# A streaming-encoder layer on eight cores: the causal convolution of each token group moved one step later, and three quarters of the input loaded through ScalarE's queue

## The edit

The convolution of group g moves from the end of step g into step g+1, behind the four z_v and the first z_b there (for group 3: into the feed-forward part, behind two gate_up). E1, which needs its result, follows directly, and two of the z_b then stand behind E1 where three stood before. ScalarE's evacuations of the convolution and VectorE's statistics move with it, and in group 3 F uses bank 0 where it used bank 4. The loads of x for groups 1 to 3 are issued by ScalarE and no longer by SyncE. In group 0 the gated rows of the third and fourth block get buffers of their own, the conversion of the spatial weights (v_wst) moves ahead of two gated blocks on VectorE, the tiles of group 1 are normalised earlier, and SyncE issues their four transposes ahead of both load_hs. The load of w_out waits for the load of hs of group 0.

```diff
--- before.py
+++ after.py
...
@@ -186,6 +187,12 @@
         def glu_of(g, k):
             return 4 * g + k
 
+        def staging(m):
+
+            if m in (2, 3):
+                return hst2[m - 2], s[f"d_hst{m}"], 16
+            return hst[m % 2], s[f"d_hst{m % 2}"], 16 * ((m - 4) // 2 + 2 if m >= 4 else 1)
+
         def ffn_chunk(p, g, c):
             return NG * OFFS[p] + PORTIONS[p] * g + c
...
-                sp.dma_start(out=xres[:, t, :], in_=x_v[:, t, :]).then_inc(s[f"d_x{t % 4}"], 16)
-
             def store_h(g, k):
                 m = glu_of(g, k)
                 lo = HALO + 512 * g
                 sp.wait_ge(s["v_glu"], m + 1)
-                sp.dma_start(out=h_d[128 * k:128 * k + 128, lo:lo + 512], in_=hst[m % 2]).then_inc(s[f"d_hst{m % 2}"], 16)
+                buf, done, _ = staging(m)
+                sp.dma_start(out=h_d[128 * k:128 * k + 128, lo:lo + 512], in_=buf).then_inc(done, 16)
 
             def load_hs(g, hf):
-                m = glu_of(g, 2 * hf + 1)
-                sp.wait_ge(s["d_hst0"], 16 * ((m + 2) // 2))
-                sp.wait_ge(s["d_hst1"], 16 * ((m + 1) // 2))
+                for k in (2 * hf, 2 * hf + 1):
+                    _, done, value = staging(glu_of(g, k))
+                    sp.wait_ge(done, value)
                 if g == 0:
                     sp.wait_ge(s["d_hsth"], 16)
...
             sp.wait_ge(s["d_wb0"], 16)
-            sp.wait_ge(s["a_sq1"], 4)
-            for k in range(4):
-                load_x(4 + k)
             sp.dma_start(out=wstf[:], in_=wst_d.rearrange("p (h i) -> p h i", h=4)).then_inc(s["d_wst"], 16)
...
@@ -265,24 +268,21 @@
             sp.wait_ge(s["v_gluh"], 1)
             sp.dma_start(out=h_d[:, 0:HALO].rearrange("(k c) t -> c k t", c=128),
                          in_=hsth.rearrange("p (k t) -> p k t", k=4)).then_inc(s["d_hsth"], 16)
+            transpose_tile(tile_of(4))
+            store_h(0, 2)
+            transpose_tile(tile_of(5))
+            store_h(0, 3)
+            transpose_tile(tile_of(6))
+            transpose_tile(tile_of(7))
             load_hs(0, 0)
-            store_h(0, 2)
-            transpose_tile(tile_of(4))
-            store_h(0, 3)
             load_hs(0, 1)
-            for t in range(5, 8):
-                transpose_tile(tile_of(t))
             for g in range(1, NG):
-                if g < NG - 1:
-                    for k in range(4):
-                        sp.wait_ge(s["a_sq1"], tile_of(4 * g + k) + 1)
-                        load_x(4 * g + 4 + k)
-                else:
+                if g == NG - 1:
                     sp.wait_ge(s["v_xs"], NT + 1)
                     sp.dma_start(out=grow[:], in_=rows_d[:, D:2 * D]).then_inc(s["d_g2"], 16)
-                    transpose_tile(1 + NT)
                 store_h(g, 0)
                 if g == NG - 1:
+                    transpose_tile(1 + NT)
                     transpose_tile(1 + NT + 1)
                 store_h(g, 1)
                 load_hs(g, 0)
...
@@ -378,15 +378,16 @@
             for i in range(NG):
                 for j in range(4):
                     v_rsqrt(4 * i + j)
+                if i == 1:
+                    for hf in range(2):
+                        gp.wait_ge(s[f"d_hs{hf}"], 64)
+                    gp.dma_start(out=wout_f[:], in_=wout_d).then_inc(s["d_wout"], 16)
                 if i >= 1:
                     for j in range(4):
                         c_rsqrt(4 * (i - 1) + j)
                 if i + 1 < NG:
                     for j in range(4):
                         x_rsqrt(1 + 4 * (i + 1) + j)
-                    if i == 0:
-                        gp.wait_ge(*dma_T(tile_of(7)))
-                        gp.dma_start(out=wout_f[:], in_=wout_d).then_inc(s["d_wout"], 16)
...
+                    z_b(i, 0)
+                    for k in range(4):
+                        conv(g, k)
                     for j in range(4):
                         stage_E1(g, j)
-                    for k in range(3):
-                        z_b(i, k)
+                    z_b(i, 1)
+                    z_b(i, 2)
                     for k in range(4):
                         stage_E2(g, k)
                     z_b(i, 3)
                 for h in range(4):
                     spatial(i, h)
                     z_u(i, h)
-                if i == 0:
-                    for j in range(4):
-                        conv(0, j)
-                else:
+                if i >= 1:
                     for j in range(4):
                         stage_F(g, j)
-                    for k in range(4):
-                        conv(i, k)
 
             g = NG - 1
             gate_up(0, 0)
             gate_up(0, 1)
+            for k in range(4):
+                conv(g, k)
+            gate_up(0, 2)
             for j in range(4):
                 stage_E1(g, j)
-            gate_up(0, 2)
             gate_up(0, 3)
+            gate_up(0, 4)
             for k in range(4):
                 stage_E2(g, k)
-            gate_up(0, 4)
             gate_up(1, 0)
             for j in range(4):
...
         def scalar_program(act):
             last_square = []
 
+            def load_x(g):
+
+                act.wait_ge(s["a_sq1"], tile_of(4 * g - 1) + 1)
+                for t in range(4 * g, 4 * g + 4):
+                    act.dma_start(out=xres[:, t, :], in_=x_v[:, t, :]).then_inc(s[f"d_x{t % 4}"], 16)
+
             def square(src, npart, out, done, count):
                 if last_square:
...
             act.wait_ge(s["d_cpk"], 16)
+            act.wait_ge(s["d_wb0"], 16)
+            load_x(1)
             for i in range(NG):
                 g = i - 1
+                if 1 <= i < NG - 1:
+                    load_x(i + 1)
                 for j in range(4):
                     gelu_v(4 * i + j)
                 if i == 0:
@@ -758,42 +773,44 @@
                         if k == 2:
                             act.wait_ge(s["p_zh"], 1)
                             act.activation(out=sigh, in_=bank(6, 128), func=AF.Tanh, scale=0.5).then_inc(s["a_thh"], 1)
+                            x_square(4)
                         tanh(glu_of(0, k), ZB_BANKS[k][0])
-                        if k >= 2:
-                            x_square(2 + k)
+                        if k == 2:
+                            x_square(5)
+                            x_square(6)
+                    x_square(7)
                 else:
-                    for k in range(3):
-                        tanh(glu_of(i, k), ZB_BANKS[k][0])
-                        if k < 2:
-                            c_normal(4 * g + 2 * k)
-                            c_normal(4 * g + 2 * k + 1)
+                    tanh(glu_of(i, 0), ZB_BANKS[0][0])
+                    for k in range(4):
+                        evacuate_conv(g, k)
+                    c_normal(4 * g)
+                    c_normal(4 * g + 1)
+                    tanh(glu_of(i, 1), ZB_BANKS[1][0])
+                    c_normal(4 * g + 2)
+                    c_normal(4 * g + 3)
+                    tanh(glu_of(i, 2), ZB_BANKS[2][0])
                     for k in range(4):
                         silu_conv(g, k)
                     tanh(glu_of(i, 3), ZB_BANKS[3][0])
                 for h in range(4):
                     gelu_u(i, h)
-                    if i == 0 and h < 2:
-                        x_square(6 + h)
-                    elif 1 <= i < NG - 1:
+                    if 1 <= i < NG - 1:
                         x_square(4 * (i + 1) + h)
-                if i == 0:
-                    for j in range(4):
-                        evacuate_conv(0, j)
-                else:
+                if i >= 1:
                     for j in range(4):
                         h_square(4 * g + j)
-                    for k in range(4):
-                        evacuate_conv(i, k)
             g = NG - 1
             silu(0, 0)
             silu(0, 1)
+            for k in range(4):
+                evacuate_conv(g, k)
+            silu(0, 2)
             for j in range(4):
                 c_normal(4 * g + j)
-            silu(0, 2)
             silu(0, 3)
+            silu(0, 4)
             for k in range(4):
                 silu_conv(g, k)
-            silu(0, 4)
             silu(1, 0)
             for j in range(4):
                 h_square(4 * g + j)
...
                 dve.wait_ge(s["p_zb"], 2 * m + 2)
-                if m >= 2:
-                    dve.wait_ge(s[f"d_hst{m % 2}"], 16 * (m // 2))
-                dve.scalar_tensor_tensor(out=hst[m % 2], in0=sig[m % 2], scalar=1.0, in1=bank(b), op0=ALU.add,
+                if m >= 4:
+                    _, done, value = staging(m)
+                    dve.wait_ge(done, value - 16)
+                dve.scalar_tensor_tensor(out=staging(m)[0], in0=sig[m % 2], scalar=1.0, in1=bank(b), op0=ALU.add,
                                          op1=ALU.mult).then_inc(s["v_glu"], 1)
 
...
                 if i == 0:
+                    dve.wait_ge(s["d_wst"], 16)
```

(45 more changed lines are left out.)

## The computation

```python
def conformer_conv_module(z, conv_w, conv_b, ln_g, ln_b):
    a, g = jnp.split(z, 2, axis=-1)
    h = a * jax.nn.sigmoid(g)
    h = lax.conv_general_dilated(h, conv_w[:, None, :], window_strides=(1,), padding=((CONV_WIDTH - 1, 0),),
        dimension_numbers=('NWC', 'WIO', 'NWC'), feature_group_count=B_WIDTH) + conv_b   # 31 taps, 512 channels
    return jax.nn.silu(layer_norm(h, ln_g, ln_b))

xn = rms_norm(h, norm1_g)
z = jnp.einsum('bsd,de->bse', xn, w_in)                  # 1024 -> 2048
y_a = gmlp_spatial_gating(z_a, ...)                      # u * (W_s LN(v) + b), blocks of 128 tokens
y_b = conformer_conv_module(z_b, ...)
h = h + jnp.einsum('bse,ed->bsd', concatenate([y_a, y_b]), w_out)
h = h + swiglu(rms_norm(h, norm2_g), w_gate, w_up, w_down)   # hidden 2816
return rms_norm(h, final_norm_g)
```

## The kernel as it stood

| | before |
|---|---|
| time, median of 3 | 740.35 us (740.11 to 741.53) |
| profiled execution, its own time | 743.15 us |
| span of the profiled core (core 0, the slowest) | 741.6 us |
| spans of the 8 cores | 729.9 to 741.6 us |
| PE busy | 693.6 us (94%) |
| DVE, ACT, POOL busy | 312.8, 181.5, 92.9 us |
| mean granted clock of TensorE, core 0 | 0.978 |

### One profiled run, no edit

How to read it: one execution, slowest core, us unless ns; L and a number is a source line. 1 busy time by engine, 2 the same in 40 slices (tenths; PEclk the granted TensorE clock), 3 DMA queues, 4 the chain that set the end, 5 groups by cost and what they waited for, 6 DMA issues and landing times.

```text
span 741.6 us, 11000 instructions; the slowest of 8 cores (729.9 to 741.6 us)
## 1 busy us (share of the span) xinstructions
PE 693.6 (94%) x3694; PEld 320.0 (43%) x3694; DVE 312.8 (42%) x372; ACT 181.5 (24%) x296; POOL 92.9 (13%) x214
## 2 busy tenths in 40 slices
PE   4877999999998699999999999999999999999994
PEld 1433444544443244444444444444444444444441
DVE  3634544544654144543333333333333343335567
ACT  4323373373353242101111101101110101103233
POOL 3201322421412021010010000100001000001112
PEclk9988999999999799999999999999999999999998
DMA  8987977074069415159062000241006300001224
GB/s 193 177 207 132 202 156 188 8 142 87 22 125 154 77 43 105 40 105 164 1 114 57 1 1 1 47 88 36 1 0 114 57 1 1 1 0 58 114 102 182
DMA packets 50998, 61.26 MB, mean 83 GB/s; under 512 B 31969, under 2 KB 42337, under 8 KB 49794
## 3 DMA queue, kind: packets, MB, share of 16 engines
q1 hardware_dynamic: 46482, 36.97, 20.2%
q0 software_dynamic: 4464, 23.59, 18.9%
HBM read 66.29 MB, written 10.52 MB: 104 GB/s over the span
## 4 chain that ended last, share of the span: by engine, by line
PE 76%; DMA 8%; DVE 4%; issue 3%; POOL 3%; ACT 2%; SPq 1%; POOLq 0%; DVEq 0%; ACTq 0%
PE psall L546 40%; PE psall L559 20%; PE psall L531 6%; DMA arena<-h_scratch 4%; PE psall L495 4%; PE psall L482 2%; DMA h_scratch<-arena 2%; POOL arena L320 2%; PE psall L437 2%; DMA arena<-w_in 1%; PE psall L461 1%; DVE arena L850 1%; PE psall L517 1%; POOL arena L316 1%; ACT arena L696 1%
## 5 line engine op out<-in xcount | busy, mean ns | idle before, releaser
L546 PE MATMUL psall<-arena 128*128 128x512 bf16 x1408 | 318.5, 380 | 0.0
L546 PEld LDWEIGHTS psall<-arena 128*128 128x128 bf16 x1408 | 138.1, 98 | 167.2 <-issue 2.6
L559 PE MATMUL psall<-arena 128*128 128x512 bf16 x704 | 164.8, 379 | 1.2 <-DVE arena L903 1.2
L897 DVE TENSOR_TENSOR arena<-arena,psall 128x512 bf16<-128x512 f32 x88 | 60.5, 688 | 208.1 <-PE psall L546 181.9
L903 DVE TENSOR_TENSOR arena<-arena,psall 128x1024 f32<-128x1024 f32 x80 | 97.6, 1221 | 87.6 <-PE psall L559 87.5
L738 ACT ACTIVATE arena<-psall 128x512 f32<-128x512 f32 x88 | 52.2, 594 | 330.0 <-PE psall L546 330.0
L559 PEld LDWEIGHTS psall<-arena 128*128 128x128 bf16 x704 | 68.7, 98 | 85.0 <-issue 2.6
L665 ACT ACTIVATE arena<-arena 128x1024 bf16<-128x1024 f32 (+1 forms) x49 | 51.7, 1055 | 94.9 <-DVE arena L903 47.1
L316 POOL TENSOR_SCALAR arena<-arena 128x1 f32<-128x1 f32 (+1 forms) x81 | 23.3, 288 | 311.2 <-ACT arena L665 238.7
L437 PE MATMUL psall<-arena 128*128 128x512 bf16 x256 | 57.2, 379 | 2.6 <-ACT arena L696 1.4
L531 PE MATMUL psall<-arena 128*128 128x512 bf16 x256 | 55.9, 379 | 1.3 <-DVE arena L897 1.3
(11 more groups left out here) (57 smaller groups left out, 296.3 us busy)
## 6 DMA issues: line engine op xcount, KB each, us to landing
arena<-h_scratch SPq DMA_DIRECT2D x32, 270.0 KB, 5.8
arena<-x SPq DMA_DIRECT2D x16, 512.0 KB, 8.1
y<-arena SPq DMA_DIRECT2D x16, 512.0 KB, 2.6
arena<-w_gate POOLq DMA_DIRECT2D x8, 512.0 KB, 8.3
arena<-w_up POOLq DMA_DIRECT2D x8, 512.0 KB, 11.6
arena<-w_in POOLq DMA_DIRECT2D x3, 1024.0 KB, 17.9
arena<-w_down POOLq DMA_DIRECT2D x3, 1024.0 KB, 7.7
arena<-w_down POOLq DMA_DIRECT2D x2, 1280.0 KB, 19.1
```

The source lines that it names most:

```text
L546: ins = pe.matmul(bank(bk), lhsT=wt[:, 1024 * c + 128 * dc:1024 * c + 128 * dc + 128], rhs=hnT[g][:, dc, :], start=(dc == 0), stop=(dc == 7))
L559: ins = pe.matmul(bank(bk + hf), lhsT=actT[ui % 2][:, c, 128 * j:128 * j + 128], rhs=wdb[p % 2][:, 1024 * c + 512 * hf:1024 * c + 512 * hf ...
L897: dve.tensor_tensor(out=actT[ui % 2][:, c, :], in0=sl[m % 2], in1=bank(PU_BANKS[m % 2]), op=ALU.mult).then_inc(s["v_act"], 1)
```

## A guess before measuring

TensorE was taken to bound the kernel, standing still for other engines and transfers. Gains of 8 (group 0), 8 (end of step 3) and 1 (F's bank), less 3, made 14 us: 740.35 to about 726 us, range 718 to 737.

## Measured

The kernel needs nearly the same time, 0.46% less.

The changed kernel takes 737.9 us (737.15 to 740.15, 12 runs), the kernel before, measured beside it, 741.44 us (740.11 to 743.2). The ratio is 0.9954, with a 95% interval of 0.9943 to 0.9964: 3.5 us faster, where 14 were forecast. The profiled execution took 737.57 us. Its slowest core is core 1, with 736.0 us; the median of the cores fell from 737.1 to 733.9 us.

The account below looks back on a forecast made before the run.

Parts of the forecast that it names:

- 5 more gained: Ahead of the end of step 3: 8 us net gained in group 0, against 3 us lost in steps 1 to 3.
- The end of step 3: Late hs and slow matmuls cost 11.7 us there; two gate_up in front fill most, counted as 8 us gained.
- 1 more for another bank of F: Output projection F of group 3: gains about 1 us from its other bank.
- Group 0: Waits and half-speed matmuls of 12.1 us on TensorE go away, 4 us given back: net 8 us gained.
- gave 4 back for the transposes: Group 0: z_v needs group 1's transposes, with two xs buffers and two tiles ahead of bias and gating: 4 us lost.
- gives hs the time of four z_v and a z_b: Group 0's convolution: placed later, it leaves hs that time to land; part of the net 8 us.
- its strongest way to a slower kernel: Loads of x from a second queue slow hs and w_out; convolution and F wait in several steps, near 746 us; slower 0.07.
- 3 us were counted: Steps 1 to 3: E1 directly behind the convolution bares evacuations, and ScalarE's load issuing delays its list a little: 3 us lost.
- the bare evacuation ahead of E1: Steps 1 to 3: E1 directly follows the convolution, so an evacuation of some 0.7 us lies bare.
- E2: Steps 1 to 3, kernel stage after E1: the forecast named no wait there and gave it no term in the sum.

## Afterwards

### Why the prediction was wrong

The direction was right and the size was not: 14 us were forecast and 3.5 measured (741.44 to 737.9 us, ratio 0.9954, interval 0.9943 to 0.9964). The main cause of the outcome: the change gains 11 to 12 us at the end of step 3 and gives about 8 back in the steps ahead of it, where the forecast had counted 5 more gained. With the end of step 3 alone changed in the kernel before, the time is 729.5 us, 8.4 us faster than the whole change. Two things give it back. One is VectorE's order in the changed steps, where the fourth statistics of the convolution's layer norm stand behind a gated block that is not ready; with that one line moved behind the statistics the changed kernel takes 728.8 us instead of 737.9. The other is the load of x on a second queue beside the load of hs; with x of groups 2 and 3 behind hs on SyncE's queue it takes 731.7 us.

**The end of step 3: right in kind, sized low.** The forecast put two gate_up in front of the late hs and counted 8 us, and 1 more for another bank of F. Measured from the start of F (the output projection) of group 2 to that of group 3, the medians of the cores are 59.3 us before and 47.9 after, 11.4 us less. The wait for hs inside the convolution fell from 9.81 us on the slowest core before to 1.91 on the slowest core after, and the matmuls behind it take 3.64 us instead of 5.55. So of the 11.7 us that this place cost, 9.8 went, where the forecast had kept 3.7 as lost to the weights that load at the same time. The wait of 1.26 us ahead of F, for which the other bank was to gain 1, is gone too (slowest cores).

**Group 0: the step that failed first.** The forecast took 12.1 us of waits and half-speed matmuls away from group 0, gave 4 back for the transposes, and kept 8. The first part holds: the first z_v of group 1 starts at 57.8 us instead of 72.2, and of these 14.4 us about 7.1 are the convolution, which only moved (7.09 us at full speed). So 7.3 us were gained by then. Part of the 4 given back shows too: on core 1 TensorE waits 2.27 us for VectorE's gating, behind the two normalised tiles, and 8 matmuls behind it take 3.51 us instead of 1.89. But the sentence that the later convolution "gives hs the time of four z_v and a z_b" took it that hs lands as fast as before. It didn't, and this is the step that failed: a wait put at nothing. SyncE issues all eight loads of hs behind four transposes, at 56.0 to 59.9 us on core 1, and ScalarE issues 2.1 MB of x for group 2 from 59.2 us on. The slowest load of hs then takes 18.2 us to land, where it took 7.2 to 8.2 us on the eight cores of the kernel before; with x behind it on the same queue it takes 10.8 us, issued at nearly the same times (55.8 to 59.7). The convolution waits 5.33 us in its middle, and its second half runs at a granted clock of 0.50, the lower of the two levels, so 1.2 GHz: 6.53 us for 64 matmuls, against 3.64 for the first half. F of group 0 starts 3.4 us later than before, at 109.1 us (median), not 8 earlier; with x behind hs it starts at 101.0.

The forecast had this mechanism, as its strongest way to a slower kernel, but as a tail and not as a term of the sum. It costs 6.2 us alone (737.9 to 731.7 us). The Trainium skill, "DMA: Bandwidth & Descriptors", section "Issuing engines are not separate DMA queues", says that issuing from several engines at once saves only the time to issue. The runs agree: with x on ScalarE's own queue hs landed after 18.2 us instead of 10.8. The same page of the Trainium skill, section "Queues, rings and completion order", says that each DMA engine takes turns between the queues that have work, a packet at a time. The landing times fit that, and no run here shows the packets' order itself.

**Steps 1 to 3: 3 us were counted, and the largest loss was missed.** The forecast saw the bare evacuation ahead of E1 at 0.7 us a step; it is 0.94 to 0.95. It put E2 at nothing: it didn't follow the chain on to it. E1 and E2 now have two z_b between them instead of three, and VectorE's list has the second gated block ahead of the fourth statistics, where the first stood in the kernel before. That block needs the tanh of the z_b that runs behind E1, and ScalarE's list has this tanh behind two normalised tiles (on core 1 in step 2 they start at 147.29 and 148.70 us, the tanh at 149.37). So VectorE stands still for 2.75 us with the statistics' input ready, the normalised tile is late, and E2 waits 1.40 us (2.45 in step 3), where it waited 0.30 (1.16) before. Behind these waits the granted clock falls, to 0.59 in the stretch of the next z_b, whose 16 matmuls take 5.08 us instead of 3.61. With all four statistics ahead of the block, E2's wait and the slow z_b go, F of group 0 to F of group 1 falls from 58.2 to 54.8 us, and the time by 9.1 us. The three steps gain 2.4, 3.4 and 3.0 us by it (medians). This one line costs more than the second queue, and it isn't the later convolution that costs it: the convolution stands where the change put it in that run.

**The sum.** By the medians of the cores the stretches changed by +3.4 us up to F of group 0, +3.3 and +1.6 us to F of groups 1 and 2, and -11.4 us to F of group 3: 3.1 us less in all, which the time shows as 3.5. The two losses, 6.2 and 9.1 us when each is removed alone, can't be taken to add. When x went behind hs and E1 and E2 moved one z_b later, the time was 729.1 us, against 731.7 and 732.0 for each of these alone: F of group 0 started at 99.8 us and its last tile then waited for VectorE (3.43 us on core 2), which waited for transposes that SyncE had issued only at 104.09 us, behind the load of the next hs. By the medians these transposes came 3.6 us behind the start of F, and 0.3 us with x behind hs alone. The same wait appeared when x stayed on ScalarE's queue but was issued after the convolution (4.73 us on core 5, 734.0 us in all). Whether the one-line order and x behind hs would add up was not tried.

### What to carry to other kernels

When a stage moves, follow its whole chain through the in-order list of every engine it touches, to the next place where the bounding engine waits: one operation in front of another that is ready can cost more than the move gains. When a load moves to a second queue, list what is in flight at that time, and put the transfer that is needed first ahead of the other, by the order on a queue or by a wait. Price the parts of a change apart where it acts in several places: here one part alone was worth 11.7 us and the whole 3.5.

### What was not expected of the hardware

Short waits can cost more than their length: with 0.95 us idle ahead of E1 and 1.40 us ahead of E2, 16 matmuls behind them took 5.08 us instead of 3.61, at a granted clock of 0.59 in that stretch. It is not on every core in every step: on core 3 of the same run the same two waits in step 1 were followed by a z_b of 3.61 us, and F of group 0 started 13.98 us behind E2's second part there, against 15.49 on core 1. And in step 3 of the kernel before, core 1 waits 1.14 us ahead of a z_b and 1.16 us at E2 right behind it, and the next z_b takes 3.61 us. What decides it is not shown here.
